# Block inversion of the gated DeltaNet layer: own PSUM banks for both halves of a level, the second gather on ScalarE's queue, inversions in parts

### Which function is being tuned?

```python
proj = h @ w_in                                   # 1024 -> q, k, v, b, a, z
qkv = jax.nn.silu(causal_depthwise_conv(qkv, conv_w))
q = l2_norm(q) * GDN_DK ** -0.5;  k = l2_norm(k)
...
decay = jnp.exp(jnp.where(incl, g[..., :, None] - g[..., None, :], -jnp.inf))
kb = k * beta[..., None]
L = jnp.where(strict, jnp.einsum('nbhcd,nbhjd->nbhcj', kb, k) * decay, 0.0)
A = L + jnp.eye(CHUNK)                            # unit lower triangular
sol = lax.linalg.triangular_solve(A, rhs, left_side=True, lower=True, unit_diagonal=True)
...
out, state = lax.scan(step, s0, (u, w, q_dec, a_qk, k_dec, g_last))
```

### Which lines change?

The two halves of a level get banks of their own: the product of `off_blocks` in bank 4 or 5, the steps of `step_blocks` in bank 6 or 5, and their transposed ones in bank 3 or 7. With that `off_blocks` waits for the additions of the level before (at the first level for the decays or the key matrices) and no longer for the masking of the half before, and moves to directly behind `project(T, 1)` for the second half; `step_blocks` is issued in three parts of 3, 3 and 2 pairs of matmuls with one set of `project` between them, and its first part no longer waits for the half before. The gather of the second group (8 transfers) is issued by ScalarE's queue at T = 16, and its inversion ends at T = 18 and not at T = 17. VectorE makes each inversion in four parts (7, 8, 2 and 2 steps and a copy): the first group's at T = 13, 14, 15 and 15, the second's at T = 17, 17, 17 and 18; before, they were whole at T = 15 and T = 17. GpSimd's clearing of the first group's inverses comes one tile earlier. The rest of a weight block is made ahead of `add_steps` in tiles with a level, and the one of T = 17 is made at T = 18. `q_eps` moves to the start of T = 18. The matmuls, the masks and the additions themselves are the same.

```diff
@@ -1156,7 +1156,9 @@
         K_AT, GRAM_AT, QUERY_AT, V_AT, SCAN_AT = 8, 9, 11, 19, 26
-        GATHER_AT, BLOCK_AT, LEVEL_AT = (12, 16), (15, 17), (19, 22)
+        GATHER_AT, BLOCK_AT, LEVEL_AT = (12, 16), (15, 18), (19, 22)
+        PARTS_AT = ((13, 14, 15, 15), (17, 17, 17, 18))
         BLOCK, PITCH = 16, 17 * 16
         def tiles4(v):
@@ -1204,7 +1206,8 @@
             w_ba = inv[:, 5, 0:KD * 2 * HEADS].rearrange("p (k n) -> p k n", n=2 * HEADS)
             k_bank, row_bank, norm_bank = bank[2], bank[3], bank[7]
             grow_bank, kk_bank, qk_bank = bank[4], bank[5], bank[6]
-            w_bank, step_bank, step_t_bank = bank[4], bank[5], bank[3]
+            w_banks, step_banks, step_t_banks = (bank[4], bank[5]), (bank[6], bank[5]), (bank[3], bank[7])
             ks_bank, vn_bank, up_bank_, o_bank = bank[2], bank[3], bank[4], (bank[5], bank[6])
             gate_in, gate_step, gate_act, gate_pe = sem("gate_in"), sem("gate_step"), sem("gate_act"), sem("gate_pe")
@@ -1214,8 +1217,9 @@
             k_turned, k_used = sem("k_turned"), sem("k_used")
             gram, diff, gram_exp, masked, q_decayed, lt_ready, qk_ready, aq_ready = (
                 sem("gram_" + v) for v in ("ready", "diff", "exp", "masked", "q_decayed", "lt", "qk", "aq"))
-            blocks_out, blocks_in, back_out, y_init, block_step, block_done = (
-                sem("block_" + v) for v in ("out", "in", "back_out", "init", "step", "done"))
+            blocks_in, back_out, y_init, block_step, block_done = (
+                sem("block_" + v) for v in ("in", "back_out", "init", "step", "done"))
+            blocks_out = [sem(f"block_out{i}") for i in range(2)]
             blocks_back = [sem(f"block_back{i}") for i in range(2)]
             v_turned_, v_scaled, x_out = (sem("v_" + v) for v in ("tok", "scaled", "x_out"))
             ke_out, ke_back = sem("ke_out"), [sem(f"ke_back{i}") for i in range(2)]
@@ -1261,6 +1265,12 @@
                 at = BLOCK * i + j
                 return v[:, :, at:at + BLOCK * m].rearrange("p b (i w) -> p b i w", w=BLOCK)[:, :, :, 0:m]
+            def gather_blocks(eng, g):
+                eng.wait_ge(lt_ready, GROUP * g + GROUP)
+                for b in range(8):
+                    eng.dma_start(u_kept[g, b].rearrange("n (j i) -> j n i", i=BLOCK), diagonal(lt, g, b)).then_inc(
+                        blocks_out[g], 16)
             with nc.Block() as block:
                 @block.sync
                 def _(sp):
@@ -1279,13 +1289,11 @@
                             sp.dma_start(ke_kept[h], ke[:, h]).then_inc(ke_out, 16)
                         if T in GATHER_AT:
                             g = GATHER_AT.index(T)
-                            sp.wait_ge(lt_ready, GROUP * g + GROUP)
-                            for b in range(8):
-                                sp.dma_start(u_kept[g, b].rearrange("n (j i) -> j n i", i=BLOCK), diagonal(lt, g, b)).then_inc(
-                                    blocks_out, 16)
-                            sp.wait_ge(blocks_out, 16 * 8 * (g + 1))
-                            if g:
+                            if g == 0:
+                                gather_blocks(sp, 0)
+                            else:
                                 sp.wait_ge(block_done, 2)
+                            sp.wait_ge(blocks_out[g], 16 * 8)
                             sp.dma_start(u16[:, 0:BLOCK * BLOCK], u_kept[g].rearrange("b n s -> (b n) s")).then_inc(blocks_in, 16)
                         if T in BLOCK_AT:
                             g = BLOCK_AT.index(T)
@@ -1387,14 +1395,14 @@
                         last.then_inc(v_turned_, 1)
                     def off_blocks(s, u):
-                        g, l, at = s // 3, 4 + s % 3, 2 * s + u
-                        if at:
-                            pe.wait_ge(w_masked, at)
+                        g, l, at, w_bank = s // 3, 4 + s % 3, 2 * s + u, w_banks[u]
+                        if s:
+                            pe.wait_ge(stepped, at - 1)
+                        elif u == 0:
+                            pe.wait_ge(gram_exp, 2 * HEADS)
                         else:
-                            pe.wait_ge(gram_exp, 2 * HEADS)
-                        if s % 3:
-                            pe.wait_ge(stepped, at - 1)
-                        else:
+                            pe.wait_ge(lt_ready, HEADS)
+                        if s % 3 == 0:
                             pe.wait_ge(blocks_back[g], 16 * 16)
                         for i in range(2):
                             h = GROUP * g + 2 * u + i
@@ -1410,36 +1418,40 @@
                                                      start=True, stop=True)
                         last.then_inc(w_ready, 1)
-                    def step_blocks(s, u):
+                    def step_blocks(s, u, part):
                         g, l, at = s // 3, 4 + s % 3, 2 * s + u
-                        pe.wait_ge(w_masked, at + 1)
-                        if l < 6:
-                            pe.wait_ge(work_zero, 4 * g + 2 * (l - 4) + u + 1)
-                        if at:
-                            pe.wait_ge(stepped, at)
-                        else:
-                            pe.wait_ge(lt_ready, HEADS)
-                            pe.wait_ge(k_used, 2 * HEADS)
...
-                        last.then_inc(step_ready, 1)
...
+                        if part == 2:
+                            last.then_inc(step_ready, 1)
                     def state_keys(t, g):
                         pe.wait_ge(state_ready, 2 * (t - 1) + g + 1)
@@ -1529,22 +1541,30 @@
                         project(T, 1)
                         if 0 <= T - K_AT < HEADS:
                             turn_k(T - K_AT)
+                        if at >= 0:
+                            off_blocks(at, 1)
                         project(T, 2)
                         if at >= 0:
-                            off_blocks(at, 1)
+                            step_blocks(at, 0, 0)
                         project(T, 3)
                         if 0 <= T - GRAM_AT < HEADS:
                             gram_of(T - GRAM_AT)
                         if at >= 0:
-                            step_blocks(at, 0)
+                            step_blocks(at, 0, 1)
                         project(T, 4)
+                        if at >= 0:
+                            step_blocks(at, 0, 2)
                         project(T, 5)
                         if 0 <= T - QUERY_AT < HEADS:
                             query_of(T - QUERY_AT)
                         if at >= 0:
-                            step_blocks(at, 1)
+                            step_blocks(at, 1, 0)
                         project(T, 6)
+                        if at >= 0:
+                            step_blocks(at, 1, 1)
                         project(T, 7)
+                        if at >= 0:
+                            step_blocks(at, 1, 2)
                         if T == 2:
                             pe.wait_ge(gate_act, 2)
                             for t in range(TT):
@@ -1615,8 +1635,8 @@
                             pool.wait_ge(gram_exp, 2 * h + 1)
                             pool.wait_ge(qk_ready, h + 1)
                             pool.tensor_tensor(q[:, h], q[:, h], inv_t[:, h], ALU.mult).then_inc(q_decayed, 1)
-                        if T in (BLOCK_AT[0] + 1, BLOCK_AT[1] + 2):
-                            g = 0 if T == BLOCK_AT[0] + 1 else 1
+                        if T in (BLOCK_AT[0], 19):
+                            g = 0 if T == BLOCK_AT[0] else 1
                             pool.wait_ge(q_decayed, GROUP * (g + 1))
                             pool.memset(inv_t[:, GROUP * g:GROUP * g + GROUP], 0.0).then_inc(inv_zero, 1)
                             pool.wait_ge(aq_ready, GROUP * (g + 1))
@@ -1696,6 +1716,8 @@
                             silu(T - 1)
                         if 1 <= T <= FIRST_V:
                             square(T - 1)
+                        if T == GATHER_AT[1]:
+                            gather_blocks(act, 1)
                         if T == 2:
                             act.wait_ge(gate_step, 4)
                             act.activation(e_, abs_, ACT.Exp, scale=-1.0).then_inc(gate_act, 1)
@@ -1812,16 +1834,21 @@
                         dve.wait_ge(qk_ready, h + 1)
                         dve.tensor_tensor(aq[:, h], inv[:, h], qk_bank[:], ALU.mult).then_inc(aq_ready, 1)
-                    def invert_blocks(g):
-                        base = 19 * g
-                        done = [base]
+                    BLOCK_STEPS = (7, 8, 2, 2)
+                    def counted_block_steps(g, part):
+                        done = [sum(BLOCK_STEPS) * g + sum(BLOCK_STEPS[:part])]
                         def step(ins):
                             ins.then_inc(block_step, 1)
                             done[0] += 1
                             dve.wait_ge(block_step, done[0])
+                        return step
```

(95 more changed lines are left out.)

### Where does the old version spend its time?

One profiled execution on the slowest core, in us unless ns is written; L12 is line 12 of the kernel. 1 busy time (PEld: TensorE's weight loads), 2 busy tenths in 40 slices (PEclk: granted clock), 3 DMA queues, 4 the chain that ended last, 5 costly groups with the idle time before them and its releaser, 6 DMA issues. The chain is left out here.

```text
span 1553.8 us, 17815 instructions
## 1 busy us (share of the span) xinstructions
PE 1462.1 (94%) x6911; PEld 1190.6 (77%) x6911; DVE 870.1 (56%) x1425; ACT 525.6 (34%) x678; POOL 75.8 (5%) x73
## 2 busy tenths in 40 slices
PE   7988999799999999998999789999989999999997
PEld 6866667678888888876888678788777888888885
DVE  5869675777777777726657533423445333343343
ACT  4523433343132222334777301132435223131331
POOL 0000001100000000020001200002110000000000
PEclk9989999879999999996999868799978999999997
DMA  8634202516556565422223210123121223322311
GB/s 269 178 102 151 81 1 82 189 55 197 183 174 205 162 207 172 136 67 98 72 92 89 48 41 28 55 82 109 54 69 59 89 89 101 95 94 89 101 54 54
DMA packets 173700, 166.04 MB, mean 107 GB/s; under 512 B 22574, under 2 KB 169148, under 8 KB 173372
## 3 DMA queue, kind: packets, MB, share of 16 engines
q1 hardware_dynamic: 173628, 165.05, 33.6%
HBM read 157.96 MB, written 7.08 MB: 106 GB/s over the span
## 5 line engine op out<-in xcount | busy, mean ns | idle before, releaser
L148 DVE TENSOR_TENSOR w_lo<-w_raw,w_hi 128x2048 fp32r<-128x2048 f32 (+1 forms) x97 | 221.2, 2280 | 108.9 <-ACT w_hi L143 108.6
L143 ACT ACTIVATE w_hi<-w_raw 128x2048 fp32r<-128x2048 f32 (+1 forms) x97 | 182.1, 1878 | 240.6 <-PE bank L155 229.0
L153 PE MATMUL bank<-h_hi_mlp,w_lo 128*128 128x512 f32 x512 | 206.3, 403 | 6.2 <-DVE h_lo_mlp L358 6.2
L153 PE MATMUL bank<-mlp_u_hi,w_lo 128*128 128x512 f32 x512 | 204.6, 400 | 0.0
L155 PE MATMUL bank<-h_hi_mlp,w_hi 128*128 128x512 f32 x512 | 203.3, 397 | 0.0
L154 PE MATMUL bank<-h_lo_mlp,w_hi 128*128 128x512 f32 x512 | 203.1, 397 | 0.0
L154 PE MATMUL bank<-mlp_u_lo,w_hi 128*128 128x512 f32 x512 | 201.6, 394 | 0.0
L155 PE MATMUL bank<-mlp_u_hi,w_hi 128*128 128x512 f32 x512 | 201.4, 393 | 0.0
L278 DVE SCALAR_TENSOR_TENSOR ada_acc<-ada_raw,c_act,ada_acc 128x256 f32<-128x256 f32 x280 | 138.8, 496 | 10.0
L153 PE MATMUL bank<-h_hi_gdn,w_lo 128*128 128x512 f32 x320 | 139.7, 437 | 0.0
L154 PE MATMUL bank<-h_lo_gdn,w_hi 128*128 128x512 f32 x320 | 131.5, 411 | 0.0
(11 more groups left out here) (306 smaller groups left out, 2120.2 us busy)
## 6 DMA issues: line engine op xcount, KB each, us to landing
w_raw<-in_ffn_w SPq DMA_DIRECT2D x64, 1024.0 KB, 5.5
ada_raw<-in_ada_w SPq DMA_DIRECT2D x44, 1024.0 KB, 5.2
w_raw<-in_gdn_w_in SPq DMA_DIRECT2D x16, 1024.0 KB, 5.9
w_raw<-in_mla_w_o SPq DMA_DIRECT2D x4, 1024.0 KB, 6.4
w_raw<-in_gdn_w_o SPq DMA_DIRECT2D x4, 1024.0 KB, 5.2
y<-in_x SPq DMA_DIRECT2D x1, 2048.0 KB, 7.9
v_tok<-in_ada_w SPq DMA_DIRECT2D x2, 1024.0 KB, 12.5
y<-in_ada_w SPq DMA_DIRECT2D x2, 1024.0 KB, 7.1
```

The source lines that it names most:

```text
L143: act.activation(w_hi[n % 2][:, 0:size[n]], w_raw[n % 2][:, 0:size[n]], ACT.Copy).then_inc(w_hi_ready, 1)
L148: dve.tensor_tensor(w_lo[n % 2][:, 0:size[n]], w_raw[n % 2][:, 0:size[n]], w_hi[n % 2][:, 0:size[n]].bitcast(F32), ALU.subtract).then_inc( ...
L153: pe.matmul(ps, s_lo, m_hi, start=first, stop=False)
```

### What were the times without the change?

| | us |
|---|---|
| time before, median of 3 (lowest to highest) | 1554.76 (1553.2 to 1555.67) |
| the profiled execution's own time | 1555.56 |
| its span | 1553.8 |
| TensorE matmul busy | 1462.1 (94%) |
| VectorE busy | 870.1 (56%) |
| ScalarE busy | 525.6 (34%) |
| GpSimd busy | 75.8 (5%) |

### What happened to the run time?

Run time went down by 0.93%.

The changed kernel takes 1549.73 us (median of 20 runs, 1526.63 to 1559.64), the kernel before 1554.88 us (20 runs, 1551.83 to 1558.41). By the medians that is 0.33% faster. Runs more than 1.5% above the fastest of their kernel count as disturbed and are left out of the ratios, which leaves the ten fastest of the changed kernel's twenty, with a median of 1542.3 us and a ratio of 0.9907, 95% interval 0.9886 to 0.9929. The forecast was 1525 us, 1512 to 1541. One thing is new in the times themselves: the runs of the changed kernel spread over 33 us, those of before over 6.6 us. The profiled execution took 1548.03 us, with a span of 1546.3 us.

What follows compares the result with a forecast made beforehand. TensorE was taken to bound the gated DeltaNet stage, except for its waits and clock falls: 15.2 - 3 + 9.8 + 10 - 2.5 = 29.5 us less, so 1525 us, range 1512 to 1541 us.

Steps and rivals of the forecast that it cites:

- The waits: Gated DeltaNet stage: TensorE's 12.5 and 2.7 us waits for VectorE go, 15.2 us, against about 3 us of new ones.
- The clock behind the wait: Low clock after TensorE's two waits comes back: 2.3 us after the short one, some 7.5 after the long, 9.8 us.
- The clock at the second levels: Narrow step matmuls at each group's second level: parts with full products between them keep most of the clock, 10 us.
- the 19.8 us of clock: The two clock gains in the sum: 9.8 us behind the waits and 10 us at the second levels.
- The switches of form: More frequent change between wide and narrow matmuls on TensorE costs about 2.5 us, an estimate.
- The way to slower: Masks, moved rests or later second scatter hold TensorE in all six levels, 5 us each: 1557 us; slower 0.03.

### Why was the prediction wrong: the waits went, the clock did not come back?

The forecast was 1525 us. Measured were 1549.73 us against 1554.88 us before, by the medians of 20 runs each.

**The waits: right, and 2.4 us short.** The step was that TensorE's two waits go, 15.2 us, for 3 us of new ones. The wait of 12.5 us came down to 4.0 us and that of 2.7 us to 1.4 us, 9.8 us in all, against 12.2 forecast. The chain named, gather behind scatter on one queue, then the inversion, then the masks, was the right one: with the second group's inversion products left out, the first wait is gone. What is left of the shorter wait hangs on GpSimd, whose clearing for the first group came one tile earlier.

**The clock behind the wait: wrong, and the first half of the miss.** The step was that a fall goes with its wait, worth 9.8 us, of which 2.3 us behind the shorter wait. That smaller part came true: behind the 1.4 us that are left the clock stayed at 1.00, where 3.4 us had been lost. Behind the longer one it did not. TensorE still stood 4.0 us in front of the step matmuls of T = 19, the granted clock went from 1.00 to 0.50 there, and it stayed at 0.50 for 24 us with TensorE busy all that time: 11.9 us lost, more than the 7.8 us of busy time lost behind the wait three times as long. Not the length of the wait set the price but what was run behind it. Behind the old wait, 15.5 us of matmuls, two runs of step matmuls among them, ran at 0.50 before the clock rose. Now the step matmuls came in parts of 3, 3 and 2 pairs with three full products between them. With the parts undone and all else as changed, the clock was low for 12 us in that tile and 5.1 us were lost, behind a wait of 3.3 us. The Trainium skill (TensorE: Matmul & The Clock Gate, Part 1: The HAM clock gate) says that a gate sets this clock by how busy the array has been of late; the trace agrees for the fall, which came with the 4.0 us wait, while a busy row alone did not bring it back: the 24 us at 0.50 show no idle time.

**The clock at the second levels: wrong, and the second half.** The step was that parts with full products between them keep the clock up, worth 10 us. They do not keep it up in every case. In the profile the second level of the first group kept 1.00, but that of the second group fell for 35 us and lost 17.1 us, where the kernel before lost 8.5. With the wait taken away the first group's fell as well, for 36 us. With the parts undone the falls came back at both second levels, yet shorter: 14 and 18 us, 6.8 and 8.5 us lost. What pulls the clock down is the form of these matmuls: pairs of 64 x 64 weights with 32 columns and 128 x 128 weights with 64 columns. In the traced executions with this form, the changed kernel and the one before among them, the clock fell at nine of ten second levels. Made in the first level's form, with the same result, they held 1.00 in both groups, in all three traced executions that have it, and the kernel took 1534.4 us. A pair also got shorter, by the starts of the matmuls in the two timelines (of the changed kernel, then in the wide form):

```profile
915.46 0.30 PE L1445 MATMUL bank<-work,inv_t 64*64 64x32 f32 x2
915.69 0.43 PE L1448 MATMUL bank<-inv_t,work 128*128 128x64 f32 x2
916.05 0.30 PE L1445 MATMUL bank<-work,inv_t 64*64 64x32 f32 x2
```

```profile
922.04 0.39 PE L1441 MATMUL bank<-work,inv_t 128*128 128x64 f32 x2
922.26 0.39 PE L1444 MATMUL bank<-inv_t,work 128*128 128x64 f32 x2
922.49 0.39 PE L1441 MATMUL bank<-work,inv_t 128*128 128x64 f32 x2
```

The smaller matmuls take longer, 0.59 us a pair against 0.45. The Trainium skill (TensorEngine Tiling (Array Packing), Key Properties) says that changing the tiling mode drains TensorE; these rows, where the 64 x 64 pieces alternate with 128 x 128, agree with it, but no run takes the drain by itself.

**The main cause**, then: the change removed 9.8 us of waits, and its parts of step matmuls lengthened each fall of the clock that came, so that 29.0 us of clock were lost in the stage and not the 26.5 us of before. Three comparisons show the price of the parts, each with and without them. By one traced execution of each, the mixer's input product went, from its first to its last matmul, from 412.2 to 400.8 us with nothing else edited, from 407.5 to 394.5 us with the second inversion's products left out and from 391.6 to 380.3 us in the wide form: 11 to 13 us each time. The times agree in the second and third, 1542.8 and 1531.1 us, 1534.4 and 1523.7 us, with intervals that do not touch; in the first, 1542.3 (the ten fastest of twenty runs) and 1538.2 us, they overlap. Both starting causes, the wait and the narrow form, had to go to get the clock back: taken away together they left 1.00 from 860 to 1010 us and 1515.3 us, although the parts were there. In the prediction's sum the 19.8 us of clock are what failed. The switches of form, put at 2.5 us, were of the right order: in the changed kernel's timeline the first full product behind small matmuls holds back the next by 0.09 us (0.32 us between their starts, 0.23 us elsewhere), and by that the 24 more changes of the six levels make some 2 us, an estimate. Of the three differences of 11 to 13 us, 0.9 to 2.1 us are left when the clock and the 0.7 us of wait are taken off; no run has the switches alone.

**The way to slower** that the prediction named, a wait and a fall at every level, came at one level of six; the others had no wait of 1 us, and where the clock fell there it did so without one. The 1557 us given for it do not follow from its own terms either: six levels at 5 us on top of 1525 us are 1555 us.

**The range** was too narrow on the slow side. Whether and where a fall comes differs from run to run: the changed kernel's runs go from 1526.6 us, close to the forecast, to 1559.6 us, above every run of the kernel before. Only one execution of the twenty was traced, so which falls the fast ones escape was not seen. Not all of the spread need come from this stage: in both traced executions of the wide form with the second inversion in place the clock also fell at about 18 to 61 and 169 to 190 us, ahead of all that was changed, and the mixer's input product began some 7 us later than in the changed kernel's trace.

### What carries over to other kernels?

A wait of TensorE that is shortened but not removed may cost as much as before, since the fall of the clock behind it is paid by the matmuls that follow; count a gain of clock only where next to nothing of the wait is left (1.4 us left the clock at 1.00 here, 4.0 us did not), and look at what runs behind it. Stretches at 0.50 with no idle time ahead of them are a cost of their own: look at the form of the matmuls in them, and try the next wider form with zeros before rearranging them. Mixing a few full products into a run of small ones is no remedy here; it drew out the low stretches that came, at a price of 11 to 13 us over this stage.

### What did the runs show of the hardware?

- The granted clock falls to 0.50 without a wait: at 972 us in the changed kernel, ten of the second level's sixteen pairs in, with TensorE's rows busy throughout.
- It can stay there long under work: 24 us in T = 19 and 35 us in the second and third level, with TensorE's rows without idle time. With the same matmuls in runs of eight pairs it was 12 and 18 us. Why the mixed order holds the clock down longer, these runs do not show.
- A larger matmul was the faster one: the pair with 128 x 128 weights and 64 columns took 0.45 us, that with 64 x 64 weights and 32 columns in its place 0.59 us.
- Of the wide form two things differ from the narrow one, the rows and columns in use and the missing changes between 64 x 64 and 128 x 128; which of them the clock answers to was not separated.
